# A two-layer hybrid model with a mixture of experts: routing and experts joined in one block, the first expert's products set among the turned tiles

**Trace summary.** The page is one execution under the profiler, slowest core; times in us unless marked ns, Lnnn a source line. Parts: engine busy times, 40 slices in busy tenths (PEclk is TensorE's granted clock), DMA queues, the critical chain, the costliest instruction groups (busy, mean ns, idle before and its releaser), DMA issues. The chain is left out here.

```text
span 1420.0 us, 21626 instructions
## 1 busy us (share of the span) xinstructions
PE 1190.9 (84%) x9062; PEld 738.9 (52%) x9062; DVE 513.4 (36%) x1062; ACT 298.4 (21%) x564; POOL 147.5 (10%) x221
## 2 busy tenths in 40 slices
PE   5999999997894898677769999999889479877771
PEld 3445444796552675454534444455755267655550
DVE  2267731347516321111131441582451542111114
ACT  2251212215212200000043115501411230000002
POOL 0000000000001222122100000000100022212110
PEclk9999999998996999999979999999999769999996
DMA  4203241003184699999951122021119359999994
GB/s 165 99 21 119 69 123 15 2 2 120 22 339 154 239 414 416 416 415 415 375 183 59 60 78 100 0 75 30 64 56 358 121 189 406 415 416 415 416 406 199
DMA packets 98898, 283.44 MB, mean 200 GB/s; under 512 B 36249, under 2 KB 37392, under 8 KB 82418
## 3 DMA queue, kind: packets, MB, share of 16 engines
q1 hardware_dynamic: 89522, 261.05, 47.6%
q0 software_dynamic: 7552, 16.80, 3.3%
q10 hardware_dynamic: 1728, 4.21, 0.8%
HBM read 264.98 MB, written 25.43 MB: 205 GB/s over the span
## 5 line engine op out<-in xcount | busy, mean ns | idle before, releaser
L1936 PE MATMUL psum<-ring,work 128*64 128x128 f32 x3328 | 208.8, 280 | 70.1 <-issue 54.4
L1936 PEld LDWEIGHTS psum<-ring,work 128*64 128x64 f32 x3328 | 188.0, 140 | 114.6 <-issue 85.3
L2402 PE MATMUL psum<-ring,work 128*128 128x512 f32 x448 | 192.8, 592 | 0.0
L496 PE MATMUL psum<-ring,work 128*128 128x512 f32 x416 | 179.4, 592 | 1.6 <-PEq L257 1.0
L2402 PEld LDWEIGHTS psum<-ring,work 128*128 128x128 f32 x448 | 85.0, 190 | 106.7 <-issue 106.7
L496 PEld LDWEIGHTS psum<-ring,work 128*128 128x128 f32 x416 | 78.9, 190 | 100.5 <-issue 99.7
L2000 ACT ACTIVATE work<-psum 128x128 f32<-128x128 f32 x62 | 17.2, 278 | 413.2 <-PE psum L1936 413.2
L1946 PE MATMUL psum<-ring,work 128*64 128x512 f32 x416 | 98.3, 593 | 2.7 <-DVE work L2018 2.7
L1378 PE MATMUL psum<-work 128*128 128x512 f32 x192 | 85.2, 593 | 3.5 <-PEq L2800 1.8
L1894 POOL DMA_INDIRECT moe_y_rows<-work,moe_dest x62 | 61.2, 987 | 163.5 <-DVE work L2029 163.5
L2029 DVE COPY work<-psum 128x512 f32<-128x512 f32 x62 | 42.9, 692 | 90.9 <-PE psum L1946 90.9
(11 more groups left out here) (542 smaller groups left out, 1449.0 us busy)
## 6 DMA issues: line engine op xcount, KB each, us to landing
ring<-in_moe_w_gate SPq DMA_DIRECT2D x52, 1024.0 KB, 23.7
ring<-in_moe_w_up SPq DMA_DIRECT2D x52, 1024.0 KB, 23.1
ring<-in_moe_w_down SPq DMA_DIRECT2D x52, 1024.0 KB, 23.5
work<-in_od_w_in SPq DMA_DIRECT2D x8, 2048.0 KB, 8.0
work<-in_ev_w_in SPq DMA_DIRECT2D x7, 2048.0 KB, 8.2
work<-in_moe_w_gate SPq DMA_DIRECT2D x12, 1024.0 KB, 24.0
work<-in_moe_w_up SPq DMA_DIRECT2D x12, 1024.0 KB, 23.8
work<-in_moe_w_down SPq DMA_DIRECT2D x12, 1024.0 KB, 24.1
```

The lines of the kernel that those rows point to most:

```text
L496: last = nc.tensor.matmul(bank, w[:, k, P * jj:P * jj + P], m.hT[:, k, :], start=(k == 0), stop=(k == KD - 1))
L1936: last = nc.tensor.matmul(bank[WIN * f:WIN * f + WIN, 0:P], x[:, k, :], w[:, k, P * f:P * f + P], start=(k == 0), stop=(k == KD - 1))
L2402: last = nc.tensor.matmul(bank, w[:, k, P * j:P * j + P], m.hT[:, k, :], start=(k == 0), stop=(k == KD - 1))
```

**Old kernel.**

| | us |
|---|---|
| median of 3 runs | 1421.96 (1417.96 to 1427.55) |
| the profiled execution | 1421.66 |
| its span in the profile | 1420.0 |
| TensorE busy | 1190.9 (84%) |
| VectorE busy | 513.4 (36%) |
| ScalarE busy | 298.4 (21%) |
| GpSimd busy | 147.5 (10%) |

**Reference program.**

```python
def _hmoe(x, w_group, b_group, w_router, b_router, w_gate, w_up, w_down):
    xt = x.reshape(-1, d)
    grp_logits = xt @ w_group + b_group
    p_top, g_idx = lax.top_k(softmax(grp_logits), 1)
    fine = (xt @ w_router + b_router).reshape(ntok, N_GROUPS, EXPERTS_PER_GROUP)
    f_val, f_idx = lax.top_k(fine[arange(ntok), g_idx[:, 0]], TOP_K_FINE)
    gate = p_top * softmax(f_val)
    combine = sum(one_hot(g_idx * EXPERTS_PER_GROUP + f_idx, N_EXPERTS) * gate[..., None], axis=1)
    for e in range(N_EXPERTS):
        hid = silu(xt @ w_gate[e]) * (xt @ w_up[e])
        y = y + (hid * combine[:, e, None]) @ w_down[e]
```

**Patch.** Routing and experts become one block, without the clearing of semaphores and the meeting of engines between them; for the first layer that clearing and meeting now stands behind the experts' block. TensorE turns two tiles, makes the gate and up products of expert 0 straight from `xs` (no copy by GpSimd), then turns the other six tiles, and goes on with expert 1. The destinations are worked out by VectorE behind the first experts: `positions` in the turn of expert 1, `places` in that of expert 2, `destinations` and `gates` in that of expert 3, with TensorE's products for them ahead of expert 2's down product. Stores of results stand four experts behind instead of three, and the result rows have 11 buffers instead of 8. Turned tiles use four PSUM banks instead of six. The fifth expert's up weight is loaded into memory that holds two gathered tiles, so its load now waits for the sixth turned tile and stands behind the sixth expert's gate and up; the fifth's down weight waits for four turned tiles instead of six. The token list for the gather (`x_from`) is worked out ahead of three operations that stood in front of it.

```diff
-Y_BUFS = 8
+Y_BUFS = 11
@@ staging
-        stages = [spare[:, n, :] for n in range(4)] + [last_down[:, n, :] for n in range(2)]
+        stages = [part[:, n, :] for part in (spare, last_down, xn) for n in ((0, 1) if part is last_down else (2, 3))]
@@ sync, one block
                 sp.dma_start(last_gate, gate).then_inc(arrived[IN_RING][0], 16)
-                sp.dma_start(last_up, up).then_inc(arrived[IN_RING][1], 16)
-                sp.wait_ge(turned_tile, 2 * len(stages))
+                sp.wait_ge(turned_tile, 8)
                 sp.dma_start(last_down, down).then_inc(arrived[IN_RING][2], 16)
+                for e in range(RING, LAST):
+                    s, src = e % RING, expert_weights(b, layer, e)
+                    sp.wait_ge(up_made, e - RING + 1)
+                    sp.dma_start(w_gate[s], src[0]).then_inc(arrived[s][0], 16)
+                    sp.dma_start(w_up[s], src[1]).then_inc(arrived[s][1], 16)
+                    if e == RING:
+                        sp.wait_ge(turned_tile, 12)
+                        sp.dma_start(last_up, up).then_inc(arrived[IN_RING][1], 16)
+                    sp.wait_ge(y_low, e - RING + 1)
+                    sp.wait_ge(y_high, e - RING + 1)
+                    sp.dma_start(w_down[s], src[2]).then_inc(arrived[s][2], 16)
@@ tensor
+                turn_tile(0)
+                turn_tile(1)
+                pe.wait_ge(arrived[0][0], 16)
+                pe.wait_ge(low_taken, 1)
+                pe.wait_ge(high_taken, 1)
+                project(xs[:, :, 0:WIN], w_gate[0], in_gate).then_inc(gate_made, 1)
+                pe.wait_ge(arrived[0][1], 16)
+                project(xs[:, :, 0:WIN], w_up[0], in_up).then_inc(up_made, 1)
+                for n in range(2, 8):
+                    turn_tile(n)
+                for e in range(1, LAST):
...
+                    project(xw[e % 2], w_up[s], in_up).then_inc(up_made, 1)
+                    if e == 3:
                         pe.wait_ge(placed, 1)
                         for i in range(2 * NT):
-                            last = nc.tensor.matmul(b.bank[0][:, 256:256 + TILES], in_slot[:, i, :], in_tile[:, i, :],
+                            last = nc.tensor.matmul(b.bank[4][:, 0:TILES], in_slot[:, i, :], in_tile[:, i, :],
                                                     start=(i == 0), stop=(i == 2 * NT - 1))
                         last.then_inc(inverted, 1)
+                    finish_down(e - 1)
@@ gpsimd
+                for e in range(1, LAST):
+                    at = look_up(pool, OFF + e, 0, SLOTS)
+                    if e == 1:
+                        pool.wait_ge(low_taken, 8)
+                        pool.wait_ge(high_taken, 8)
...
+                    if e == 4:
+                        pool.wait_ge(dest_ready, 1)
+                    if e >= 4:
+                        store(e - 4)
@@ scalar
+                take_low(0)
+                take_low(1)
+                silu_of(0)
+                for n in range(2, 8):
+                    take_low(n)
+                for e in range(1, LAST):
+                    silu_of(e)
@@ vector
+                for n in range(2):
+                    take_high(n)
+                gated_of(0)
+                for n in range(2, 8):
+                    take_high(n)
+                for e in range(1, LAST):
+                    take_turned(e - 1)
+                    gated_of(e)
+                    take_y(e - 1)
+                    if e == 1:
+                        positions()
+                    if e == 2:
+                        places()
+                    if e == 3:
+                        destinations()
+                        gates()
@@ between and behind the blocks
-        b.end_layer()
-        onward = onward_from()
-        with nc.Block() as block:
...
+        if layer == 0:
+            b.free(tag)
```

More of the change, by code:

```diff
@@ L139, in sem, with free @@
         return self.sems[name]
+    def free(self, tag):
+        self.nc.clear_and_free_semaphores([self.sems.pop(name) for name in list(self.sems) if name.startswith(tag)])
+        self.nc.all_engine_barrier()
     def end_layer(self):
@@ L1571, in moe @@
         xw = [spare[:, 1, KD * WIN * n:KD * WIN * (n + 1)].rearrange("p (k s) -> p k s", k=KD) for n in range(2)]
-        y = [hT[:, n, :] for n in range(Y_BUFS)]
+        y = [spare[:, 3, 0:T], spare[:, 3, T:D], spare[:, 2, T:D]] + [hT[:, n, :] for n in range(KD)]
         tail_y = spare[:, 2, 0:D // 2]
@@ L1593, in moe, with look_up @@
         arrived = b.arrived[layer]
+        onward = onward_from()
         with nc.Block() as block:
+            xw_ready, gate_made, up_made, silu_ready, hid_ready, hid_turned, hid_T_ready, y_low, y_high, y_ready = (
+                sem(n) for n in ("xw_ready", "gate_made", "up_made", "silu_ready", "hid_ready", "hid_turned",
+                                 "hid_T_ready", "y_low", "y_high", "y_ready"))
+            tail_xw, tail_gate, tail_up, tail_silu, tail_hid, tail_turned, tail_hid_T, tail_low, tail_high, tail_y_ready = (
+                sem(f"tail_{n}") for n in ("xw", "gate", "up", "silu", "hid", "turned", "hid_T", "low", "high", "y_ready"))
+            stored, tail_stored, tail_free = [sem(f"stored{n}") for n in range(Y_BUFS)], sem("tail_stored"), sem("tail_free")
+            all_stored, tail_to, tail_seen = sem("all_stored"), sem("tail_to"), sem("tail_seen")
+            in_gate, in_up, in_turned, in_y = b.bank[0:4]
+            LAST = E - 1
+            loads_of_last = LAST // RING
+            def look_up(eng, at, low, high):
+                return eng.value_load(table[0:1, bass.ds(at, 1)], min_val=low, max_val=high)
             ids, scaled, exps, ranked = (sem(n) for n in ("ids", "scaled", "exps", "ranked"))
@@ new lines, in _ @@
+                s = LAST % RING
+                sp.wait_ge(up_made, LAST - RING + 1)
+                sp.wait_ge(y_low, LAST - RING + 1)
+                sp.wait_ge(y_high, LAST - RING + 1)
+                sp.sem_inc(tail_up, 1)
+                sp.sem_inc(tail_low, 1)
+                sp.sem_inc(tail_high, 1)
+                sp.wait_ge(tabled, 2)
+                sp.sem_inc(table_seen, 1)
+                with sp.Fori(0, look_up(sp, TOTAL, 1, TAILS)) as t:
+                    src = expert_weights(b, layer, look_up(sp, EXPERT + t, 0, E - 1))
+                    sp.wait_ge(tail_up, t + 1)
+                    sp.dma_start(w_gate[s], src[0]).then_inc(arrived[s][0], 16)
+                    sp.dma_start(w_up[s], src[1]).then_inc(arrived[s][1], 16)
+                    sp.wait_ge(tail_low, t + 1)
+                    sp.wait_ge(tail_high, t + 1)
+                    sp.dma_start(w_down[s], src[2]).then_inc(arrived[s][2], 16)
@@ new lines, in _ @@
+                sp.wait_ge(up_made, LAST - 1)
+                sp.wait_ge(y_low, LAST - 1)
+                sp.wait_ge(y_high, LAST - 1)
+                onward.first_loads(sp)
+                by_choice = b.y_rows.rearrange("(w i p h) c -> w i p (h c)", w=2, i=NT, h=2)
+                sp.wait_ge(all_stored, 1)
+                for i in range(NT):
+                    sp.dma_start(onward.results[0][:, i, :], by_choice[0, i]).then_inc(onward.fetched[i], 16)
+                onward.later_loads(sp)
@@ L1635, in _, with scatter, store @@
                                                  bass.IndirectOffsetOnAxis(x_from[:, n:n + 1], 0)).then_inc(tile_in[n], 16)
+                def scatter(result, to):
+                    return nc.gpsimd.indirect_dma_start(rows, bass.IndirectOffsetOnAxis(to, 0), result, None,
+                                                        bounds_check=2 * Y_TOP - 1, oob_is_err=False)
+                def store(e):
+                    pool.wait_ge(y_ready, e + 1)
+                    scatter(y[e % Y_BUFS], dest[:, e:e + 1]).then_inc(stored[e % Y_BUFS], 16)
@@ new lines, in _ @@
+                pool.wait_ge(tabled, 2)
+                pool.sem_inc(table_seen, 1)
+                pool.wait_ge(up_made, LAST - 1)
+                tail_copy(look_up(pool, START, 0, SLOTS))
+                for e in range(LAST - 4, LAST):
+                    store(e)
+                with pool.Fori(0, look_up(pool, TOTAL, 1, TAILS)) as t:
+                    pool.wait_ge(tail_y_ready, t + 2)
+                    pool.sem_inc(tail_seen, 1)
+                    scatter(tail_y, tail_dest[:, :]).then_inc(tail_stored, 16)
+                    at = look_up(pool, START + 1 + t, 0, SLOTS)
+                    pool.wait_ge(tail_up, t + 2)
+                    tail_copy(at)
+                    pool.wait_ge(tail_stored, 16 * t + 16)
+                    pool.wait_ge(tail_xw, t + 2)
+                    pool.sem_inc(tail_free, 1)
@@ L1637, in _ @@
+                for n in range(Y_BUFS):
+                    pool.wait_ge(stored[n], 16 * len(range(n, LAST, Y_BUFS)))
+                pool.sem_inc(all_stored, 1)
+                onward.pool(pool)
             @block.tensor
@@ L1654, in _, with turn_tile @@
                 last.then_inc(traced, 1)
```

(126 more changed lines are left out.)

211 lines of the change are left out of this document (19 added, 192 removed).

**Effect.** The edit saved 1.4% of the run time.

The changed kernel takes 1401.51 us (median of 5 runs, 1398.55 to 1411.5) against 1421.96 us before (of five runs too); the ratio is 0.9858 with a 95% interval of 0.9814 to 0.9902. It is faster by 1.4%, 20.5 us. Faster by over 1%, which came true, had been given a chance of 0.28.

The account below looks back on a forecast made before the run. The prediction took the experts' stage as bound by the weight stream. About 6 us a layer, 12 in two, less 1 us for the clearing and meeting, against 1421.96 us before, gave 1411 us, 1402 to 1420 in 8 of 10 cases.

Parts of the forecast that it names:

- Faster by over 1%: Whole kernel: more than 1% faster than before, chance 0.28; within 1% had 0.67, slower by over 1% had 0.05.
- What bounds the stage: Experts' stage: the weight stream bounds it, DMA full at 414 GB/s; its start and what it must still move count.
- The early gate and up weights: SyncE's queue, second layer: sixth expert's gate and up go out near 1150.5 us, some 16 us earlier, itself not the gain.
- the fifth expert's up weight: SyncE's queue: its load fits into the stretch where the queue runs dry and costs nothing.
- the dry stretch: Weight queue, second layer: runs dry between about 1159 and 1165.7 us, and is full from there on.
- The time until expert 0's down product: Second layer: product at 1165.7 us against 1166.5 for the stream's start before, 0.8 us gained; gate and up add 5.1.
- Expert 0's products: TensorE, second layer: gate and up products follow two tiles taken out by 1144.5 us, taking 5.4 us or 7 at half clock.
- The six tiles: TensorE, second layer: six tiles turned after expert 0's gate and up, at 1.25 us each, ending at 1158 us.
- Evacuation and GpSimd's copy: After the six tiles, second layer: both done at 1160 us; gate, turn, up and down then take 5.7 us more.
- Nothing is lost where the work went: Experts 2 and 3: destinations' work delays TensorE by 3 to 5 us, but it runs ahead of the stream there.
- The clearing and the meeting behind the first layer: Behind the first layer's experts: clearing and meeting give 1 us of the gain back.
- The way to the other side: TensorE stays at half clock, six tiles take 2 us each, stream runs dry a second time: nothing won, 1425 us.

**Why the prediction was right in kind and too small in size.**

**What bounds the stage: right.** It was said that the stream of expert weights bounds each experts' stage and that its start decides. After the change DMA is still full at 413 GB/s until the stage ends. In all eight traces (before, changed twice, and five altered kernels), each stage ended 207.6 to 211.6 us after the issue of the sixth expert's down weight, while that issue itself moved by 12.5 us, from 39.2 to 51.7 us after the routing's start.

**The early gate and up weights are no gain in themselves: right.** It was said that they go out some 16 us earlier, but that the down weight stands behind them in the queue and waits for expert 0's down product. They went out 16.7 us earlier in the second layer, the stage became 10.2 us shorter, and that is close to the 11.0 us by which the down weight moved. With gate and up held back in the queue by 3.1 and 3.7 us, and nothing else slower, the stages changed by only +0.4 and -0.1 us. It was also said that the fifth expert's up weight, which now has to be loaded within the stage, fits where the queue runs dry. It did, but the dry stretch ahead of the down weight was some 1.4 us and not the 6.7 forecast.

**The time until expert 0's down product: too long by 4.6 us, and this is the step that failed.** The forecast counted 0.8 us a layer for the earlier start of the stream at that product, and 6 us a layer in all; it was 5.4 us, and the stages became 10.2 us (second layer) and 7.7 us (first) shorter. The sum put the product at 1165.7 us of the second layer. It was at 1160.0, which is 1161.1 when the 1.1 us are added by which the whole layer began earlier. The terms of it, each against the rows:

- Expert 0's products were put behind the second tile's evacuation, at 1144.5. They wait only for the first tile's, which holds their 64 slots, and the gather came somewhat earlier: 1141.74, or 1142.85 in the layer's time, 1.7 us sooner.
- They took 4.5 us and not 6, since the clock rose during them: 1.5 us.
- The six tiles took 6.28 us and not 7.5. The 1.25 us for a tile came from a row of before in which the clock was still low at the start: 1.2 us.
- Evacuation and GpSimd's copy took 1.6 us and not 2: 0.4 us. Expert 1's gate, expert 0's turn, expert 1's up and expert 0's down product took 5.8 us and not 5.7.

With 5.4 instead of 0.8 us for the stream's start, and the 5.1 us of weights already in, the sum would have been 10.5 us for the second layer, where 10.2 was measured. In the first layer the down weight had gone out 3.0 us sooner before than in the second (48.7 us after the routing's start against 51.7), so less was to be won: it moved by 7.4 us, and the stage became 7.7 us shorter. The forecast took the second layer's sum for both.

The two stages together give 17.9 us in the traces, and the part between them another 2.1; behind the second stage 0.9 us is lost. That makes 19.1 us, near the 20.5 us between the medians.

**The main cause, which the prediction's sum held but didn't name.** It is the work for the destinations leaving the path to the first evacuation, and hardly the reordering that gives the change its name. Before, VectorE took its first turned tile out of PSUM 30.2 us after the second routing's start, behind all of that work; in the changed kernel at 19.8 us. With VectorE's and TensorE's work for the destinations put back ahead of it, and all else as changed, it was at 30.0 us and the kernel took 1424.29 us: ratio 1.0006 to before, the whole gain gone, stages 9.8 and 8.4 us longer. With VectorE's part alone put back it was at 25.3 us and the kernel took 1413.15 us (0.9925), stages 5.0 and 6.3 us longer; TensorE's products at half clock, the wait around them and the four small operations of VectorE behind them make up the rest.

With only the reordering undone, all eight tiles turned before expert 0, the kernel took 1405.61 us (0.9883 against 0.9858 and 0.9865 for the changed kernel, intervals that overlap). By the stages the reordering's share lies between 0 and 4 us a layer; a repeat of the same kernel spreads by 1.4 us, so more can't be said. With both undone, what the single block, expert 0 without GpSimd's copy, the gather's earlier list and the buffers bring together, it took 1419.41 us (0.9988, interval 0.9960 to 1.0016).

The changed kernel and these three with one or both parts undone (the late work for the destinations, the reordering) can be read both ways. Without the reordering too, the destinations' work put back makes the stages 7.6 and 5.3 us longer. The reordering with that work still ahead makes them longer, by 1.9 and 0.7 us, and not shorter.

**Nothing is lost where the work went: right.** It was to delay TensorE by 3 to 5 us behind the first experts, ahead of the stream. In both layers it held TensorE for 2.9 us, 0.86 us of waiting for VectorE and 1.99 us of products, and DMA's share there was 1.02 and 1.03 in the second layer.

**The clearing and the meeting behind the first layer: 1 us was to be lost, a figure with no row behind it, and at most 0.6 us shows.** TensorE's first transposes of the next part began 25.3 us after that part's first load before, and 25.3 to 25.9 us in the seven traces with the clearing and meeting there. From that first load to the routing of the second layer 423.0 us passed before and 420.9 after, 419.5 to 421.5 in the seven. Why this became shorter stays open.

**The way to the other side** was that TensorE stays at half clock through the six tiles, and that the stream runs dry a second time. In one trace of the changed kernel the full clock came during expert 0's products, in the other just ahead of them, and in both ahead of the six tiles. The stream did not run dry again: DMA's share was 1.00 to 1.03 in every stretch from 1164 to 1199 us. In the kernel with the destinations ahead TensorE waited 3.0 us, then 1.7 us, and the clock was at 0.50 up to 1159 us, through the products for the destinations and into expert 0's, which took 5.6 us for their 64 records. In the two traces of the changed kernel, where the last wait ahead of them was 0.8 and 0.3 us, the same 64 took 4.5 and 3.7 us. So a wait of TensorE cost twice here, by its length and by the clock of what followed.

**What to carry to other kernels.**

Where a stage is bound by a stream of loads that waits on a ring's slots, look for the issue after which the queue never runs dry again, and count only what moves that one. Here every us on the path to the first expert's down product cost about a us of the stage, while the gate and up weights ahead of it in the queue had some 2 to 4 us of slack: 3.1 and 3.7 us later they lengthened what follows the down weight by 1.1 and 0.1 us, 4.0 and 5.1 us later (all tiles turned first) by 1.9 and 2.9 us. Bookkeeping whose result is needed only later belongs behind the first work of the bound stage, where the other engines have idle time; here this brought more than the reordering of the products did. And compare stages from their own start: the profiled execution alone shows half of the gain.

**What the runs showed of the hardware that wasn't expected.**

Up to 9.5 us of the spread between the profiled executions comes from TensorE's clock in a part that all these kernels share. In the stretch from 352 to 372 us, well ahead of the first routing, the granted clock was 1.00 (2.4 GHz) in four traces and 0.50 (1.2 GHz) in three, with one at 0.70. In this order: before, changed.

```profile
352.00:372.00 20.00, 18.13 (x262) 14.54 (x260) 15.87 (x25) 9.07 (x15) 0.00 (x0) 1.00 0.01 2
```

```profile
352.00:372.00 20.00, 20.00 (x241) 18.67 (x241) 9.23 (x16) 4.73 (x11) 0.00 (x0) 0.50 0.01 2
```

TensorE was busy for all of the 20 us at the low clock. Equal groups of 16 records in the trace of the changed kernel confirm that it really was slow, 3.67 us against 2.00 us once the clock was up:

```profile
364.80 3.67 PE L1319 MATMUL psum<-work,ring 128*128 128x64 f32 x16
373.64 2.00 PE L1319 MATMUL psum<-work,ring 128*128 128x64 f32 x16
```

The four traces at 1.00 there begin the first routing at 440.6 to 441.9 us, the three at 0.50 at 449.5 to 450.1, and the one between at 446.5. That is the 8.6 us which the profiled execution after lost. The Trainium skill, "TensorE: Matmul & The Clock Gate", section "What's actually happening", says that a hardware monitor sets the rate by how busy the engine has been. That agrees with the clock of 0.50 behind the waits in the routing told above; in the stretch above the engine was busy throughout at the low clock, and what decides there stays open.
